# Moving the low weight halves of the input projections from GpSimd to VectorE

**Profiler page.** How to read it: one execution, slowest core, us unless ns; L and a number is a source line. 1 busy time by engine, 2 the same in 40 slices (tenths; PEclk the granted TensorE clock), 3 DMA queues, 4 the chain that set the end, 5 groups by cost and what they waited for, 6 DMA issues and landing times.

```text
span 2112.2 us, 43440 instructions
## 1 busy us (share of the span) xinstructions
PE 2085.1 (99%) x17731; PEld 1999.5 (95%) x17731; DVE 1145.9 (54%) x2065; ACT 787.2 (37%) x1117; POOL 611.3 (29%) x462
## 2 busy tenths in 40 slices
PE   7999999999999999999999999999999999999998
PEld 7999999989999899999899998999999998999998
DVE  6422315235153359987257633674347632779886
ACT  5311223223232244455234432442234422356544
POOL 2444443425334240002330243114331242312000
PEclk9999999999999999999999999999999999999999
DMA  7333554736537434456554345353545346342444
GB/s 256 101 85 95 153 170 106 220 110 160 175 101 196 138 90 136 117 164 218 151 134 114 106 115 140 101 146 94 143 121 135 83 120 165 92 134 71 114 123 137
DMA packets 455933, 281.46 MB, mean 133 GB/s; under 512 B 19656, under 2 KB 446216, under 8 KB 454435
## 3 DMA queue, kind: packets, MB, share of 16 engines
q1 hardware_dynamic: 455739, 278.73, 47.6%
HBM read 249.87 MB, written 45.99 MB: 140 GB/s over the span
## 4 chain that ended last, share of the span: by engine, by line
PE 90%; DVE 6%; ACT 2%; issue 1%; POOL 0%; DMA 0%; SPq 0%; DVEq 0%; ACTq 0%; POOLq 0%
PE ps L460 61%; PE ps L713 11%; PE ps L1596 2%; PE ps L1693 2%; PE ps L1668 2%; PE ps L1697 2%; PE ps L1484 1%; PE ps L1629 1%; PE ps L1411 1%; PE ps L1509 1%; PE ps L1355 1%; DVE h_lo L579 1%; DVE h_lo L595 1%; PE ps L1338 1%; PE ps L1420 1%
## 5 line engine op out<-in xcount | busy, mean ns | idle before, releaser
L432 POOL TENSOR_TENSOR w_lo<-w_raw,w_hi 128x512 fp32r<-128x512 f32 x456 | 608.9, 1367 | 1159.5 <-ACT w_hi L416 831.4
L460 PE MATMUL ps<-h_hi,w_hi 128*128 128x260 f32 x3808 | 781.1, 286 | 6.0 <-DVE h_lo L595 5.4
L460 PE MATMUL ps<-h_hi,w_lo 128*128 128x260 f32 x3808 | 767.7, 283 | 0.0
L460 PE MATMUL ps<-h_lo,w_hi 128*128 128x260 f32 x3808 | 766.1, 283 | 0.0
L460 PEld LDWEIGHTS ps<-h_hi,w_hi 128*128 128x128 f32 x3808 | 589.8, 189 | 18.8 <-issue 9.3
L460 PEld LDWEIGHTS ps<-h_hi,w_lo 128*128 128x128 f32 x3808 | 587.3, 189 | 0.0
L460 PEld LDWEIGHTS ps<-h_lo,w_hi 128*128 128x128 f32 x3808 | 586.4, 188 | 0.0
L416 ACT ACTIVATE w_hi<-w_raw 128x2048 fp32r<-128x2048 f32 x106 | 203.2, 1917 | 528.5 <-PE ps L460 511.3
L563 DVE TENSOR_TENSOR scratch<-ps,rstd 128x520 f32<-128x520 f32 x48 | 33.6, 700 | 266.0 <-PE ps L460 265.4
L1976 ACT ACTIVATE scratch<-ps,scratch 128x128 f32<-128x128 f32 (+3 forms) x128 | 66.4, 524 | 120.2 <-DVE scratch L2490 119.8
L713 PE MATMUL ps<-h_hi,w_hi 128*128 128x260 f32 x384 | 108.5, 282 | 0.2 <-issue 0.2
(11 more groups left out here) (439 smaller groups left out, 2829.1 us busy)
## 6 DMA issues: line engine op xcount, KB each, us to landing
w_raw<-in_w_in SPq DMA_DIRECT2D x112, 1024.0 KB, 5.9
w_raw<-in_w_out SPq DMA_DIRECT2D x48, 512.0 KB, 5.3
scratch<-in_cache_kv_sel SPq DMA_DIRECT2D x256, 64.0 KB, 2.0
scratch<-in_cache_kv_win SPq DMA_DIRECT2D x128, 128.0 KB, 2.5
scratch<-in_cache_kv_cmp SPq DMA_DIRECT2D x256, 64.0 KB, 2.0
out_kvw_s<-in_cache_kv_win SPq DMA_DIRECT2D x24, 512.0 KB
x_scratch<-xy SPq DMA_DIRECT2D x2, 4160.0 KB, 15.7
x_res<-x_scratch SPq DMA_DIRECT2D x32, 260.0 KB, 2.7
```

The lines of the kernel that those rows point to most:

```text
L432: ins = nc.gpsimd.tensor_tensor(WL[:, t.w, k:k + 4, 0:n], WR[:, t.p, k:k + 4, 0:n], WH[:, t.w, k:k + 4, 0:n].bitcast(F32), ALU.subtract)
L460: mm = nc.tensor.matmul(PS[0:m, bank + c, 0:HALF], lhsT=w[:, t.w, k, 0:m], rhs=h[:, k, c * HALF:(c + 1) * HALF], start=(at == 0 and x == 0 ...
```

**Starting point.**

- median of 3 runs: 2113.45 us (2113.28 to 2113.89)
- profiled execution: 2114.01 us, span 2112.2 us
- TensorE matmul busy: 2085.1 us (99%)
- VectorE busy: 1145.9 us (54%), 2065 instructions
- ScalarE busy: 787.2 us (37%)
- GpSimd busy: 611.3 us (29%), of which 608.9 us in 456 low-half operations
- granted TensorE clock: 0.999 of full speed
- longest waits of TensorE: 9.5 us for a DMA at the start, 5.4 us for `h_lo`, 0.5 us for `w_lo`

**Reference program.**

```python
def pool_mlstm_layer(x, ...):
    h = rmsnorm(x, norm_g)
    proj = jnp.einsum('btd,de->bte', h, w_in)          # 2048 -> 7176
    u, z_p, q, k, v, o, z_m, gts = split_cols(proj, ...)
    y_pool = pool_mix(buf, T, w_pool, pool_scale) * jax.nn.silu(z_p)
    ...                                                # chunked matrix memory, 4 heads of 256
    return x + jnp.einsum('bte,ed->btd', jnp.concatenate([y_pool, y_m], axis=-1), w_out), ...

def nsa_layer(x, ...):
    proj = jnp.einsum('btd,de->bte', rmsnorm(x, norm_g), w_in)   # 2048 -> 7216
    q, kv_c, kv_s, kv_w, gts, z = split_cols(proj, ...)
    ...                                                # three attention branches, 4 groups of 4 heads
    return x + jnp.einsum('bte,ed->btd', o * jax.nn.silu(z), w_out), ...
```

**Change tried.** A new helper makes a whole tile's low half in one VectorE operation and waits for its own count. It is called at fixed places of VectorE's program, one call a tile. GpSimd keeps the first three pooling tiles and the second output tile of the first layer.

```diff
+        def tile_lo(dve, t):
+            dve.wait_ge(S["w_hi"], t.n + 1)
+            if t.n == P_BASE + 3:
+                dve.wait_ge(S["w_split"], t.n)
+            nc.vector.tensor_tensor(WL[:, t.w], WR[:, t.p], WH[:, t.w].bitcast(F32), ALU.subtract
+                                    ).then_inc(S["w_split"], 1)
+            dve.wait_ge(S["w_split"], t.n + 1)
 ...
         def _(pool):
-            split_lo(pool, Tile(P_BASE, 0))
-            with pool.Fori(0, (O0_BASE - 1) // 2) as i:
-                for j in range(2):
-                    split_lo(pool, Tile(2, j, i, 2))
+            for j in range(3):
+                split_lo(pool, Tile(P_BASE, j))
+            pool.wait_ge(S["w_split"], O0_BASE + 1)
             split_lo(pool, Tile(O0_BASE + 1, 0))
 ...
-            pool.wait_ge(S["w_split"], A_BASE + 2)
-            with pool.Fori(0, (O1_BASE - A_BASE) // 2) as i:
-                for j in range(2):
-                    split_lo(pool, Tile(A_BASE + 2, j, i, 2))
 ...                                            # pooling group g
                 if g:
+                    tile_lo(dve, t1)
                     empty0(dve, t0, ub[:, 0, 16:536])
+                    tile_lo(dve, t2)
                 empty0(dve, t1, ub[:, 1, 16:536])
 ...
                 STT(pl[:, :, TP:TA], us, 1.0 / w, ub[:, :, 528:536], ALU.mult, ALU.subtract
                     ).then_inc(S["pl_ready"], 1); own.done("pl_ready")
+                tile_lo(dve, t3)
                 empty0(dve, t2, zt[:, 0])
+                tile_lo(dve, Tile(P_BASE, 4 * g + 4))
                 empty0(dve, t3, zt[:, 1])
 ...                                            # head h
                 for j in range(4):
+                    tile_lo(dve, Tile(M_BASE, j + 1, h, 10))
                     empty0(dve, Tile(M_BASE, j, h, 10), ...)
 ...
+                tile_lo(dve, Tile(M_BASE, 5, h, 10))
                 empty0(dve, Tile(M_BASE, 4, h, 10), vT[:, 0])
 ...
                 ins.then_inc(S["key_w_or_zq"], 1); own.done("key_w_or_zq")
+                tile_lo(dve, Tile(M_BASE, 6, h, 10))
 ...
                 for j in range(2):
+                    tile_lo(dve, Tile(M_BASE, 7 + j, h, 10))
                     empty0(dve, Tile(M_BASE, 6 + j, h, 10), vT[:, j])
 ...
+                tile_lo(dve, Tile(M_BASE, 9, h, 10))
                 if h < 3:
                     new_states()
                 empty0(dve, Tile(M_BASE, 8, h, 10), kT[:, 0])
 ...
                 if h == 3:
                     y_lo(dve, own, 0, range(7))
+                tile_lo(dve, Tile(M_BASE, 10, h, 10))
                 empty0(dve, Tile(M_BASE, 9, h, 10), kT[:, 1])
 ...                                            # attention group g
                 for j in range(0 if g else 1, 10):
+                    tile_lo(dve, Tile(A_BASE, 14 * g + j + 1))
 ...
                 dve.wait_ge(S["dec_or_probs_t"], 4 + g + 1)
+                tile_lo(dve, Tile(A_BASE, 14 * g + 11))
 ...
+                    if n in (6, 10, 14):
+                        tile_lo(dve, Tile(A_BASE, 14 * g + 12 + (n - 6) // 4))
 ...
             y_lo(dve, own, 1, range(10, KT))
+            tile_lo(dve, Tile(O1_BASE, 1))
```

**Forecast.** TensorE, busy 2085 of 2112 us, was taken as the bound, so only its gaps count: 14.5 + 3 + 7 + 2 - 2 = 24.5 us, so 2138 us. It predicted 2137 us, 8 times in 10 between 2126 and 2148.

**After the run.** The kernel now needs 2.3% more time.

The changed kernel takes 2162.43 us against 2113.58 us before: a ratio of 1.023 (95% interval 1.022 to 1.0241), 48.9 us slower.

A forecast was written before the change was run, and what follows sets the result against it.

The forecast's parts named there:

- the four pooling gaps: Fourth tile of each pooling group: its low half stands behind operations needing the two transposes; 3.6 us lost in the last group.
- The heads' ends: Next head's tile waits for the new VectorE operation: about 1 us, three times, 3 us in the sum.
- the 4 us saved: At a head's end: the 16 state updates before the new operation should shrink by 4 us without GpSimd's blocking.
- Attention: Attention groups: 1 us ahead of the maxima of each of four groups, 0.3 us at twelve later steps; 7 us.
- the output projections' starts: Starts of the two output projections: may add 2 us.
- The twelve later steps: Attention, after the maxima: 0.3 us lost at each of twelve steps, part of the 7 us.
- the first maxima: Attention: 1 us lost ahead of the maxima of each of four groups, part of the 7 us.
- the list of places: Where TensorE would lose time: pooling 14.5 us, heads' ends 3, attention 7, starts of the output projections 2.
- the price of a gap: Losses counted as TensorE's waiting time, such as 3.6 us in the last pooling group; no clock loss named.
- The pooling stage: Four pooling groups together lose 14.5 us, the first a little more since VectorE is late there.
- That term: Faster VectorE operations give back little, as TensorE waits only 5.4 us for h_lo; taken as 2 us gained.

**Why the prediction was right in direction and far too small.**

**The main cause.** At the places that cost most, the low halves are late because of where they stand in VectorE's in-order program, behind waits that have nothing to do with the weights. In each pooling group the fourth tile's operation stands behind the wait for two transposes that TensorE issues directly ahead of that tile. With it put ahead of that wait, and nothing else altered, the kernel took 2142.3 us instead of 2162.4; with the second tile of the first head and the third tile of the first attention group also put ahead of their foreign waits, 2128.5 us. All 110 operations stayed on VectorE, so neither its load nor the operation's length explains these 33.9 us of the 48.9.

**What held.** The forecast was slower, because TensorE, 99% busy, starts each tile only when its low half is counted. It named the four pooling gaps, at 3.6 us each; they measure 3.32, 3.21, 3.31 and 3.32 us.

**What came near by luck.** The heads' ends were put at about 1 us each and measure 1.14, 1.13 and 1.14. But the figures given for them leave no wait: an operation of 2.29 us, reached at 375.3 less the 4 us saved, ends at 373.6, before the tile is due at 373.8. And the 16 state updates of a head gave back 3.4 us, not 4. Attention was put at 7 us and the output projections' starts at 2. From the first attention group's key scores to the end, second output projection included, the kernel loses 8.8 us, but not where the forecast had it. The twelve later steps, put at 0.3 us each, show no wait of TensorE at all, and the waits behind the first maxima are about 0.5 us a group, not 1. Instead TensorE waits 0.73 us in each group ahead of a transpose and 0.4 us ahead of key scores, each time for a VectorE operation that stands behind a new low half.

**Step that failed: the list of places.** The prediction went through the pooling groups, the heads' ends, the attention steps and the starts of the output projections, and passed over the starts of the first head and of the first attention group. The first head's second tile stands behind VectorE's wait for the broadcast gate rows, and TensorE waits 4.97 us for it; the first attention group's third tile stands behind the chain of elementwise work on the normalisation, and TensorE waits 6.25 us. Each puts the kernel 7.8 us further behind, lost clock included: 15.6 of the 25.4 us by which the kernel is slower than the forecast. Both could be read before. The timeline of the kernel before shows VectorE idle for the gate rows while TensorE works through its tile, harmless then, since GpSimd made the halves; and it shows the third attention tile starting long before the last operation of the elementwise chain:

```profile
251.87 0.06 DVE L2186 MEMSET scratch<- 128x4 f32 x1 [10.97 <-DMA scratch<-gate_scratch]
...
252.81 0.94 DVE L2194 TENSOR_SCALAR scratch<-scratch 128x512 f32<-128x512 f32 x2
...
983.38 0.51 PE L460 MATMUL ps<-h_hi,w_hi 128*128 128x260 f32 x2 [0.49 <-POOL w_lo L432]
...
987.70 0.32 DVE L2341 TENSOR_TENSOR scratch<-x_res,scratch 48x160 f32<-48x160 f32 x1
```

A low half put behind the first two rows ends at about 256.0, and its tile is due at about 250.8 (269.66 in the changed kernel, less the 18.9 us that it was behind). One put behind the last row ends at about 990.3, for a tile that started at 983.38.

**Step that failed: the price of a gap.** The sum counted a gap of TensorE as its own length. Behind five of the six long gaps the granted clock is 0.50, that is 1.2 GHz instead of 2.4, for 2.6, 2.6, 6.2, 5.8 and 4.0 us (six pairs of matmuls at 0.43 us each in the first two, the windows of the others). A pair takes 0.24 us at full clock, so about 45% of these 21.2 us is lost, an estimate of 9.5 us, with 2.8 us behind the longest stretch alone. The pooling stage was put at 14.5 us and costs 18.9, of which 13.2 are idle. With 27 spare matmuls in each pooling gap, the halves being as late as in the changed kernel, TensorE kept its clock, the stage ended 5.4 us earlier and the kernel took 2156.1 us instead of 2162.4. That ties the lost clock of this stage to the idle time. For the two later gaps no such filling was tried; with their operations moved ahead, the gaps shrank to nothing and to 1.39 us, and the half clock went with them. In the Trainium skill, the page "TensorE: Matmul & The Clock Gate" says in Part 1, under "What's actually happening", that "the default state is throttled, and activity releases the throttle". Behind five of the six gaps the trace agrees, with 0.50 behind the idle time and 1.00 once matmuls have run again; behind the first it shows 1.00 from the start.

**Where the gain of the freed VectorE went.** Ending GpSimd's blocking gave VectorE 123.7 us back. The 64 state updates of 128x256 fell from a mean of 698 to 485 ns. The Trainium skill states on the page "SBUF — State Buffer", under "Who interferes with whom", that a VectorE instruction with two SBUF inputs contends with a GpSimd instruction that reads SBUF. The 213 ns agree with it. With GpSimd's operations cut to 4 of 128 columns and nothing given to VectorE, the updates take 485 ns as well, and VectorE's busy time falls by 124.7 us. But this time lay almost wholly off the path: the kernel before gained 5.2 us by it at most, where the prediction had allowed 2 us. That term was small, as forecast, and may have been undersized.

**The account.** TensorE's waits, the first one of the execution left out, grow from 9.4 to 44.9 us in the two traces, by 35.5 us. The half clock adds 9.5 us by the estimate above, less about 1.6 us that the kernel before lost to it behind a gap of its own (3.5 us at a clock of 0.52). That makes 43.4 of the 47.9 us between the spans; the last 4.5 us is not assigned. With the six operations moved, 14.9 us of the slowdown are left, most of it in small gaps: 1.1 us at each head's end, 2.8 us before the first output projection, and 1.9 us in each attention group, where the kernel before had 0.4. That these come from place as well was not tried. In the attention groups TensorE waits not for a low half but for other VectorE operations behind one, so there VectorE's added volume isn't ruled out.

**What to carry to other kernels.**

Work moved to an engine that runs in order inherits every wait that stands ahead of it there: for each new place, look at what that engine waits for just before it, and compare the time with when the bottleneck needs the result. Go through all places, the starts of stages first, since a wait that was harmless in the old program becomes a gap in the new one. And where TensorE is the bottleneck, a gap of some microseconds can cost more than its length (behind five of the seven gaps from 2.83 to 6.25 us here), so look at the granted clock of the stretch behind it, not only at the idle time.

**What the hardware showed that was not expected.**

Gaps of nearly the same length were not followed by the same clock. In the changed kernel a gap of 3.32 us at 77.12 was followed by full clock, one of 3.21 us at 130.75 by half clock for 2.6 us, and one of 3.32 us at 240.09 by half clock for 6.2 us. A gap of 2.83 us ahead of the first output projection left the clock alone in the changed kernel (1.00 from 811 to 814 us), while with the fourth tiles moved the same 2.83 us was followed by a mean of 0.60 in the next 4 us. In the kernel before, a gap of 3.14 us was followed by full clock for 1.0 us and only then by 3.5 us at 0.52. So the price of one such gap can't be told from its length in these runs; over the changed kernel's five it was about 1.2 to 2.8 us each.
